# First weights in two pieces, and later places for the spread products and the z transposes of an encoder layer on 8 cores

## The diff under test

The first two weight tiles are loaded in two pieces. The first 384 columns of each (three k rows, 192 KB a tile) go ahead of x's second row, the rest behind the third. ScalarE and VectorE split the pieces one by one. In the shared first two tiles a pass runs over both tiles before the next pass, from the second row on with `wl*XH` ahead of `wh*XL`, and the eighth row is grouped by tile. The filter network's first products move one row later, the spread products from rows 4 and 6 of tile 2 to rows 6 and 7, the transposes of the first z from tile 3's row 7 and tile 4's rows 0 and 2 to tile 4's rows 0, 2 and 3, and `own_sums` from row 4 to row 5. Counts of semaphores that shift by two are left out below.

```diff
-RING = 8
+PIECE = 3 * P
...
@@ -430,13 +430,15 @@
 
             load(prm[:, :], A["prm"], prm_in)
             rows(0)
-            load(wraw[0][:, :], A["wz"][0], wz_in[0])
-            load(wraw[1][:, :], A["wz"][1], wz_in[1])
+            for i in range(2):
+                load(wraw[i][:, 0:PIECE], A["wz"][i][:, 0:PIECE], piece_in)
             rows(1)
             load(feat[:, :], A["feat"], filt_in)
             load(fw1[:, :], A["fw1"], filt_in)
             load(fw2[:, :], A["fw2"], filt_in)
             rows(2)
+            for i in range(2):
+                load(wraw[i][:, PIECE:], A["wz"][i][:, PIECE:], wz_in[i])
             rows(3)
...
-            sp.wait_ge(w_lo, 1)
+            sp.wait_ge(w_lo, 3)
             load(wraw[0][:, :], A["wz"][2], wz_in[0])
...
-            sp.wait_ge(w_lo, 2)
+            sp.wait_ge(w_lo, 4)
             load(wraw[1][:, :], A["wz"][3], wz_in[1])
...
-            def products(i, k, first, last):
-
-                for w, x, ready in ((wh, XH, x_hi), (wh, XL, x_lo), (wl, XH, w_lo)):
-                    if first and w is wh:
-                        pe.wait_ge(ready, k + 1)
+            def first_products(k, w, x, tiles=(0, 1)):
+
+                if x is XL:
+                    pe.wait_ge(x_lo, k + 1)
+                elif w is wh:
+                    pe.wait_ge(x_hi, k + 1)
+                for i in tiles:
+                    if k in (0, PIECE // P) and x is XH:
+                        pe.wait_ge(w_hi if w is wh else w_lo, i + 1 + 2 * (k > 0))
+                    for a, n in CHUNKS:
+                        ins = mm(acc(i)[:, a:a + n], cols(w[i], k, P), x[:, k * T + a:k * T + a + n],
+                                 start=k == 0 and w is wh and x is XH, stop=k == KD - 1 and x is XL)
+                    if k == KD - 1 and x is XL:
+                        ins.then_inc(pz_mm, 1)
+
+            def products(i, k, last):
+
+                for w, x in ((wh, XH), (wh, XL), (wl, XH)):
                     if k == 0:
-                        pe.wait_ge(w_hi if w is wh else w_lo, i + 1)
+                        pe.wait_ge(w_hi if w is wh else w_lo, i + 3)
                     for a, n in CHUNKS:
                         ins = mm(acc(i)[:, a:a + n], cols(w[i % 3], k, P), x[:, k * T + a:k * T + a + n],
                                  start=k == 0 and w is wh and x is XH, stop=k == KD - 1 and w is wl)
@@ -587,11 +602,20 @@
...
             def shared_first(aside):
 
-                for k in range(KD):
-                    for i in range(2):
-                        products(i, k, True, k == KD - 1)
+                for k in range(KD - 1):
+                    first_products(k, wh, XH)
+                    if k == 0:
+                        first_products(k, wh, XL)
+                        first_products(k, wl, XH)
+                    else:
+                        first_products(k, wl, XH)
+                        first_products(k, wh, XL)
                     if k in aside:
                         aside[k]()
+                for i in range(2):
+                    first_products(KD - 1, wh, XH, (i,))
+                    first_products(KD - 1, wl, XH, (i,))
+                    first_products(KD - 1, wh, XL, (i,))
...
             warm_up()
-            shared_first({0: lambda: (filter_layer(0, 0), filter_layer(0, 1)), 1: lambda: filter_layer(0, 2)})
+            shared_first({1: lambda: (filter_layer(0, 0), filter_layer(0, 1)), 2: lambda: filter_layer(0, 2)})
             shared(2, {0: lambda: (filter_layer(1, 0), filter_layer(1, 1)), 1: lambda: filter_layer(1, 2),
-                       4: lambda: spread_rx(0), 6: lambda: spread_rx(1)})
-            shared(3, {7: lambda: turn_z(0, 0)})
-            shared(4, {0: lambda: turn_z(0, 1), 2: lambda: turn_z(0, 2), 4: own_sums, 7: own_turn})
+                       6: lambda: spread_rx(0), 7: lambda: spread_rx(1)})
+            shared(3, {})
+            shared(4, {0: lambda: turn_z(0, 0), 2: lambda: turn_z(0, 1), 3: lambda: turn_z(0, 2), 5: own_sums, 7: own_turn})
             shared(5, {1: lambda: turn_z(1, 0), 3: lambda: turn_z(1, 1), 5: lambda: turn_z(1, 2)})
             shared(6, {})
             shared(7, {1: lambda: turn_z(2, 0), 3: lambda: turn_z(2, 1), 5: lambda: turn_z(2, 2)})
...
+            def first_split(i, part):
+                a, b = ((0, PIECE), (PIECE, TILE))[part]
+                act.wait_ge(*((wz_in[i], 16) if part else (piece_in, 32)))
+                fn(wh[i][:, a:b], wraw[i][:, a:b], ACT.Copy).then_inc(w_hi, 1)
...
             x_high(0)
-            split(0)
-            split(1)
+            first_split(0, 0)
+            first_split(1, 0)
             x_high(1)
             x_high(2)
+            first_split(0, 1)
             filter_turns(0, 0)
+            first_split(1, 1)
             filter_turns(0, 1)
             x_high(3)
             filter_turns(0, 2)
...
+            def first_low(i, part):
+                a, b = ((0, PIECE), (PIECE, TILE))[part]
+                dve.wait_ge(w_hi, 2 * part + i + 1)
+                tt(wl[i][:, a:b], wraw[i][:, a:b], wh[i][:, a:b].bitcast(F32), ALU.subtract).then_inc(w_lo, 1)
...
             x_low(0)
-            low(0)
-            low(1)
+            first_low(0, 0)
+            first_low(1, 0)
             x_low(1)
             x_low(2)
+            first_low(0, 1)
+            first_low(1, 1)
             x_low(3)
             argument(0)
```

More of the change, by code:

```diff
@@ L310, in build @@
         y_out = sem("y_out")
-        const_ready = sem("const_ready")
+        const_ready, piece_in = sem("const_ready"), sem("piece_in")
         turn_ready, filt_mm, filt_lin, filt_arg, filt_sin, hst_ready, filt_step = [
@@ L469, in _ @@
             for i in range(4, 2 * CT):
-                sp.wait_ge(w_lo, i - 1)
+                sp.wait_ge(w_lo, i + 1)
                 load(wraw[i % 2][:, :], A["wz"][i], wz_in[i % 2])
@@ L603, in shared @@
                 for k in range(KD):
-                    products(i, k, False, k == KD - 1)
+                    products(i, k, k == KD - 1)
                     if k in aside:
@@ L657, in filter_block @@
                     pe.wait_ge(lag_ready, 3)
-                pe.wait_ge(w_lo, 2 * CT + high_piece(n)[0] + 2)
+                pe.wait_ge(w_lo, 2 * CT + high_piece(n)[0] + 4)
                 high = high_piece(n)[1]
@@ L1565, in argument @@
                                         ).then_inc(filt_arg, 1)
+            def first_low(i, part):
+                a, b = ((0, PIECE), (PIECE, TILE))[part]
+                dve.wait_ge(w_hi, 2 * part + i + 1)
+                tt(wl[i][:, a:b], wraw[i][:, a:b], wh[i][:, a:b].bitcast(F32), ALU.subtract).then_inc(w_lo, 1)
             def low(i):
-                dve.wait_ge(w_hi, i + 1)
+                dve.wait_ge(w_hi, i + 3)
                 tt(wl[i % 3][:, :], wraw[i % 2][:, :], wh[i % 3][:, :].bitcast(F32), ALU.subtract).then_inc(w_lo, 1)
@@ L1719, in table_low @@
             def table_low(s):
-                dve.wait_ge(w_hi, 2 * CT + s + 2)
+                dve.wait_ge(w_hi, 2 * CT + s + 4)
                 if s == 0:
```

## The computation

```python
xn = _rmsnorm(x, attn_norm_w)
proj = xn @ w_in                          # 1536 Hyena columns, 256 q, 128 kv, 32 rope
u = _short_conv(hy, conv_w, conv_b)       # 3 taps along the sequence
x0, x1, v = jnp.split(u, 3, axis=-1)
z = v * x1                                # then a long convolution of z with filters made by a small sine network
y_hy = x0 * (longconv(z, filters) + z * filt_bias)
y_mla = _mla(q_lat, kv_lat, k_rope, ...)
x = x + concat(RMSNorm(y_hy), RMSNorm(y_mla)) @ w_out
x = x + square(relu(RMSNorm(x) @ w_mlp1)) @ w_mlp2
x = x + sigmoid(x @ w_ple_gate) * RMSNorm(p @ w_ple_proj)
```

## Where the time went without the edit

| what | value |
|---|---|
| profiled execution, its own time | 487.56 us |
| its span, slowest core (core 4) | 485.8 us |
| spans of cores 0 to 7 | 485.6, 483.6, 483.4, 482.9, 485.8, 484.1, 483.1, 484.2 us |
| PE, DVE, ACT, POOL busy | 98%, 69%, 53%, 23% |
| granted clock, core 4, 16 to 20 us, 20 to 24 us, 24 to 28 us | 0.74, 0.83, 1.00 |
| moved in 12 to 16, 16 to 20, 20 to 24 us | 277, 357, 301 GB/s |
| first row of x taken up by ScalarE, cores 4 and 7 | 7.29, 9.48 us |

### Its profile

One profiled execution on the slowest core, in us unless ns is written; L12 is line 12 of the kernel. 1 busy time (PEld: TensorE's weight loads), 2 busy tenths in 40 slices (PEclk: granted clock), 3 DMA queues, 4 the chain that ended last, 5 costly groups with the idle time before them and its releaser, 6 DMA issues. The chain is left out here.

```text
span 485.8 us, 7449 instructions; the slowest of 8 cores (482.9 to 485.8 us)
## 1 busy us (share of the span) xinstructions
PE 474.3 (98%) x2950; PEld 407.1 (84%) x2950; DVE 334.3 (69%) x420; ACT 258.6 (53%) x444; POOL 112.6 (23%) x81
## 2 busy tenths in 40 slices
PE   8899999999999999999999999999999999999996
PEld 6588688788899975555556999999999999999996
DVE  2470479846426176999898567567999986676766
ACT  4496553422123648788982131346666665555554
POOL 0000130000000133689997210033222322000000
PEclk9899999999999999999999999999999999999999
DMA  8999711202015110000005800319977798788801
GB/s 201 315 292 286 228 61 45 98 1 86 1 54 164 51 43 0 2 0 1 1 1 148 298 2 4 127 46 291 312 249 214 276 289 266 253 256 261 251 32 55
DMA packets 19415, 67.55 MB, mean 139 GB/s; under 512 B 2610, under 2 KB 3731, under 8 KB 19124
## 3 DMA queue, kind: packets, MB, share of 16 engines
q1 hardware_dynamic: 19380, 67.06, 44.2%
HBM read 66.40 MB, written 0.66 MB: 138 GB/s over the span
## 5 line engine op out<-in xcount | busy, mean ns | idle before, releaser
L1535 DVE TENSOR_TENSOR wsl<-ring,wsh 128x1024 fp32r<-128x1024 f32 x69 | 90.6, 1337 | 21.7 <-ACT wsh L1288 21.5
L1288 ACT ACTIVATE wsh<-ring 128x1024 fp32r<-128x1024 f32 x69 | 72.8, 1058 | 36.0 <-PE ps L948 36.0
L947 PE MATMUL ps<-xwp,wsh 128*128 128x320 f32 x256 | 66.5, 347 | 0.0
L947 PE MATMUL ps<-hidp,wsh 128*128 128x320 f32 x256 | 66.1, 346 | 0.0
L948 PE MATMUL ps<-xwp,wsl 128*128 128x160 f32 x256 | 60.4, 236 | 0.0
L948 PE MATMUL ps<-hidp,wsl 128*128 128x160 f32 x256 | 60.4, 236 | 0.0
L1457 POOL TENSOR_TENSOR Y<-Y,prod 128x512 f32<-128x512 f32 (+1 forms) x30 | 50.3, 1689 | 7.6 <-DVE prod L1535 5.7
L577 PE MATMUL ps<-XH,wh 128*128 128x512 f32 (+1 forms) x192 | 50.4, 371 | 0.3 <-ACT wh L1110 0.3
L948 PEld LDWEIGHTS ps<-xwp,wsl 128*128 128x128 f32 x256 | 48.9, 191 | 0.0
L948 PEld LDWEIGHTS ps<-hidp,wsl 128*128 128x128 f32 x256 | 48.9, 191 | 0.0
L577 PE MATMUL ps<-XL,wh 128*128 128x512 f32 (+1 forms) x192 | 48.3, 360 | 0.0
(11 more groups left out here) (255 smaller groups left out, 975.3 us busy)
## 6 DMA issues: line engine op xcount, KB each, us to landing
ring<-ring SPq DMA_DIRECT2D x81, 512.0 KB, 5.6
xraw<-xT SPq DMA_DIRECT2D x8, 640.0 KB, 13.3
xtok<-xtok SPq DMA_DIRECT2D x10, 512.0 KB, 6.9
ring<-wz SPq DMA_DIRECT2D x8, 512.0 KB, 8.5
early<-ring SPq DMA_DIRECT2D x3, 512.0 KB, 6.0
wql<-wql SPq DMA_DIRECT2D x1, 1024.0 KB, 5.7
plew<-plew SPq DMA_DIRECT2D x1, 1024.0 KB, 13.1
fmask<-mask SPq DMA_DIRECT2D x2, 384.0 KB, 11.7
```

Source lines behind the costliest of these rows:

```text
L947: mm(out, cols(wsh[i % SPLIT], k, P), moving, start=k0 + k == 0, stop=k0 + k == last)
L1288: fn(wsh[i % SPLIT][:, :], raw_tile(r)[:, :], ACT.Copy).then_inc(ws_hi, 1)
L1535: return V_.tensor_tensor(out, a, b, op)
```

## A guess before measuring

TensorE was taken to set the time, the end hanging on the spread-to-rxo chain. The later spread takes back the earlier start, summing to +0.0 to +0.8 us on the slowest core: 488.1 us, range 487.2 to 489.5.

## On the chip

Change in run time: +0.82%.

The changed kernel takes 491.36 us (median of 4 runs, 490.41 to 492.06) against 487.41 us for the kernel before in the same comparison: the ratio is 1.0082, 95% interval 1.0062 to 1.0102. It is slower by 0.8%, some 4 us.

What follows compares the result with a forecast made beforehand.

Steps and rivals of the forecast that it cites:

- within 0.2%: Whole kernel: time within 0.2% of the kernel before, chance 0.55, against faster 0.08 and slower 0.37.
- the chain from the spread to rxo: From the spread product at 57.88 to TensorE's wait for rxo at 96.16: fixed order between ScalarE and VectorE, 38.3 us.
- The stalls at tile 3's weights: After the later spread, TensorE idles about 1.4 us for tile 3's weights.
- an earlier start would be given back by the later spread: Tile 2: spread two rows, 3.5 us, later, 15.7 us after tile 2's start, thus at 57.8 to 58.4.
- a wait of 1.8 us at rxo: TensorE at rxo's unmoved turn: the wait might lower the granted clock, costing 1.7 us on all cores: 489.7 us.
- the sum: Whole kernel: +0.0 to +0.8 us on the slowest core, while the fast cores lose their lead.
- tile 2's start on the slowest core: Start of TensorE's work: tile 2 starts near 42.1 on core 4, near 42.7 on a core like 7, instead of 45.74.
- 640 KB less ahead of x's second row: Early loads: weights worth 2.4 us at 270 GB/s, taken from ahead of row 1 and the features.
- The later place of the third z transpose: Third z transpose, some 0.4 us later against the chain, may hold ScalarE 0.3 us.

## Review

### Why the prediction was right and wrong

The prediction was 488.1 us with 487.2 to 489.5; 491.36 us was measured. It held "within 0.2%" likeliest, and it was slower by 0.8%.

**Main cause.** TensorE comes to the turn of rxo 2.02 us before rxo is ready and its clock then falls to half; that is the largest part of the 4 us. With the turn moved one row later and all else as changed, the wait was 0.26 us, the clock stayed at 1.00 on all cores and the ratio to the kernel before fell from 1.0082 to 1.0015: 3.3 us. The wait exists because the third z transposes, whose copy ScalarE makes ahead of work that rxo needs, were moved a row nearer to the turn, and the spread product, with which the chain to rxo begins, two rows back, while the turn stayed. The turn came 9.67 to 9.69 us behind the third transposes on every core of the changed kernel and of the four variants that were run. TensorE's own list between the two took 7.66 to 7.68 us where the wait was 2.0 us, and 9.41 to 9.44, one row of passes more, where it was 0.24 to 0.28.

Either move is enough for a wait of two microseconds. With the spread alone put back it was still 2.01 to 2.02 us and the ratio 1.0039 (1.0009 to 1.0069). With the spread alone moved back in the kernel before, a wait of 1.88 to 1.92 us stood at the first z transposes instead. With spread and transposes put back and the early pieces kept, the ratio was 1.0002 (0.9985 to 1.0019).

**Right in the main: the end hangs on the chain from the spread to rxo, not on tile 2's start.** The chain, which starts with ScalarE's copy of the spread product and goes on between ScalarE and VectorE, was put at 38.3 us and took 37.84 on all cores of the changed kernel; the spread was put 15.7 us behind tile 2's start and came at 15.77 on the slowest core. The stalls at tile 3's weights (1.4 us said, 1.46 measured) and at rxo (1.8 said, 2.02 measured) were there. That an earlier start would be given back by the later spread was right as a mechanism: on core 4 tile 2 started 3.5 us sooner (42.26 against 45.74) and the spread 0.1 us later (58.02 against 57.88). One reading behind it was too simple: in the kernel before, that copy came directly behind the filter's second sine in ScalarE's list on every core, so the chain began as much at the sine as at the spread. And the distance from the spread to the end, 427.9 us before, isn't fixed: it was 429.3 us on the slowest core of the changed kernel and 425.9 with the turn one row later, as TensorE's own list and clock come in behind rxo.

**Wrong: the clock was taken to hold.** The prediction knew that a wait of 1.8 us at rxo might lower the granted clock, as the wait for the features had done on core 4 before, and named 1.7 us for it; but it put this down as the strongest way to a slower time and left it out of the sum. It happened on all eight cores and cost 1.81 us on the slowest (391.45 against 389.64 us from the turn of rxo to the end). With the spread alone put back, six cores lost clock behind the same wait and two kept it: from the turn to the end the six took 391.10 to 392.76 us, the two 389.48 and 390.08.

**Wrong in size: tile 2's start on the slowest core.** The sum held 42.1 to 42.7 us for the start of the third weight tile (tile 2). Six cores came at 41.78 to 43.08, but two at 44.80 and 45.24, and the slowest core makes the time. The term took for granted that 640 KB less ahead of x's second row bring it and the pieces 2.4 us sooner. The pieces were taken up at 8.45 to 12.00 us, on the mean 10.14, where the first whole tile had been taken up at 9.87 on the mean; the second row came at 12.87 instead of 14.34, 1.5 us sooner, and on core 5 at 15.30. On the two late cores tile 2 waited also for the copy of tile 0's sums (1.31 us on core 0, 0.41 on core 5), which ScalarE makes behind squares of x that wait for their rows to land (1.08 us on core 5). So the spread there was at 60.57 and 61.01 us instead of the 58.4 us of the sum, 2.6 us late.

**A small term with the wrong sign.** The later place of the third z transpose was to hold ScalarE, and with it the chain, for 0.3 us. VectorE did wait 0.22 us for ScalarE behind it on core 5, but a gap of 0.51 us just ahead of that, which the kernel before had, was gone, and the chain came out 0.44 us shorter.

Together: the spread came 3.13 us later instead of at most 0.5, the clock cost 1.81 us instead of nothing, and the chain was 0.44 us shorter: 4.50 us of span against the 0.0 to 0.8 of the sum.

What stays open: why a wait of the same length lowers the clock on most cores but not on all (below), and how much of the 0.15% that the changed kernel with the later turn still loses is real, as its interval (0.9995 to 1.0035) holds 1. What the early pieces would gain with the full clock and every place put back isn't shown, as that run's clock was at 0.81 around the start of tile 2.

### What to carry to other kernels

Where engines run their lists in order, a start that comes sooner is worth only what the next fixed chain lets through: find the instruction that begins that chain, and look whether the distance from there to the end is the same on all cores (here 427.9 us on a core that ends at 482.9 as on one that ends at 485.8). If an instruction that feeds such a chain is moved back, move the one that asks for its result by as much: compare the work that lies between the two in the engine's list (7.67 us here) with the time that the other engines need (9.68). And count a wait of TensorE with the clock it may cost behind it, about as much again here. Last, read a load's gain on the slowest core: on the mean of the cores x's second row came 1.5 us sooner, on the slowest core it came at 15.30 us, later than on any core before.

### What the runs showed of the hardware

TensorE's clock fell behind some waits of one to two microseconds and held behind others as long. In the changed kernel eight waits of 2.00 to 2.02 us at the turn of rxo were followed by passes at about half speed on all eight cores. With the spread alone late, eight waits of 1.88 to 1.92 us did the same (0.66 to 0.78 again, in the lower of the two stretches of 5 us behind them). With the spread put back, six of eight waits of 2.01 to 2.02 us were followed by a fall, and cores 1 and 2 kept 1.00. Near the start, waits of 1.11 to 1.89 us for the filter's features, on two cores of the kernel before and three with the spread late, were followed by 0.73 to 0.76 in 16 to 20 us.

The clock held at 1.00 behind waits of 2.05 us at 12.46 us and 1.93 us at 45.11 us (two cores of the kernel with the later turn), of 1.88 us at 59.14 us (a core with the spread put back), of 1.16 to 1.43 us for tile 3's weights on every core with the late spread, and of 0.24 to 0.28 us. So the length of a wait doesn't tell by itself, and a wait of two microseconds must be taken as a risk, not as a sure cost.

The passes started 1.23 us apart behind the wait and 0.59 us in full flow, about twice, and whole stretches of 1 us behind it read a granted clock of 0.50. The Trainium skill, "TensorE: Matmul & The Clock Gate", section "What's actually happening", says that the array's clock has two states, 1.2 and 2.4 GHz, and that idling lets it fall to the lower one; by the spacing of the passes and the 0.50 the trace agrees for these falls. It doesn't for the run with the early pieces alone: there all eight cores read 0.81 in 36 to 45 us, and on core 4 passes started 0.66 us apart, with no such wait ahead.

The early loads moved less per microsecond when the first weights came in pieces of 1,536 bytes per partition instead of 4,096: the mean of the eight cores was 248 GB/s in 8 to 12 us against 293 before, and 199 against 224 in 4 to 8 us. The variants agree: 242 to 260 GB/s in 8 to 12 us with the pieces, 300 with whole tiles. No run here separates the size of the pieces from the order of the loads.
